# Banded attention: scores, a memory copy and the probabilities reordered; a sum of squares moved behind the second tile

### Which function is being tuned?

```python
def swa_prompt(q, k, v, sink):            # 8 blocks, each against itself and the one before
    s = jnp.einsum('nbqkgd,nbskd->nbkgqs', qb, kk) * (HEAD_DIM ** -0.5)
    p = sink_softmax(s, mask, sink)
    o = jnp.einsum('nbkgqs,nbskd->nbqkgd', p, vv)

def memory_kv(mem, g_mem, w_ck, w_cv):    # independent of the attention blocks
    mm = rmsnorm(mem, g_mem)
    mk = (mm @ w_ck)
    mv = (mm @ w_cv)

def trunk_layer(x, ...):
    h = rmsnorm(x, p['g_mix'])
    proj = h @ p['w_in']                  # the "in" products
    ...
    x = x + concat([lru_out, attn_out]) @ p['w_out']
    x = x + cross_attend(rmsnorm(x, p['g_xattn']), mk, mv, w_cq, w_co)   # the "cq" products
```

### Which lines change?

Five edits. The third chunk's ones-matmul of the norms "mix" and "xattn" goes behind the second product tile. The scores of block b + 2 are issued at the end of step b, ahead of the turning of the values, and not at the start of step b + 1 behind it. The second memory tile of a step is copied out by ScalarE, behind the step's exponentials, and not by VectorE. VectorE takes the first memory tile ahead of the rotation of the queries and keys, and forms the probabilities with no second tile ahead of them. Two waits guard the readers of the memory tiles later on.

```diff
             def plain(stage, pair0, pairs, feed, norm=None):
                 tile(stage, pair0, 0, 0, feed=feed)
                 if norm:
-                    sum_squares(norm, CH, 2 * KT)
+                    sum_squares(norm, CH[:2], 2 * KT)
                 tile(stage, pair0, 1, NC)
+                if norm:
+                    sum_chunk(norm, CH, 2, 2 * KT)
...
             def block_step(b, s, more=True, rot=True):      # TensorE
 
-                if more:
-                    scores(b + 1)
                 pe.wait_ge(p_done, b + 1)
                 turn_p(b, s, 0)
...
                 weigh(b, 1).then_inc(pv_mm, 1)
+                if rot:
+                    scores(b + 2)
                 if more:
                     turn_v(b + 1)
...
             turn_v(0)
+            scores(1)
             pe.wait_ge(memn_lo_done, 1)
...
+            def take_memory(b, s):                          # ScalarE
+                act.wait_ge(mem_mm, b * 2 + 2)
+                if s == 0:
+                    to = mem_kT[:, bass.ds(b + 1, 1), :].squeeze(1)
+                else:
+                    to = mem_v[:, 1, bass.ds(b * P - P, 2 * P)]
+                act.activation(to, ps[:, 7, 256:512], ACT.Copy).then_inc(kv_ev, 1)
+
             def block_step(b, s, more=True):
...
                 if more:
                     exps(b + 1, 1 - s)
+                take_memory(b, s)
+                if more:
                     take_v(b + 1, 1 - s)
...
-            def take_memory(b, s, j):                       # VectorE
+            def take_memory(b, s):
-                dve.wait_ge(mem_mm, b * 2 + j + 1)
+                dve.wait_ge(mem_mm, b * 2 + 1)
...
                 maxima(b + 1, 1 - s, steps)
+                take_memory(b, s)
                 if rot:
                     rope(b + 2, s, steps)
                 stage_v(b + 1)
-                for j in range(2):
-                    take_memory(b, s, j)
                 probabilities(b + 1, 1 - s, steps)
...
-            take_memory(NB - 1, 1, 0)
+            take_memory(NB - 1, 1)
...
-            take_memory(NB - 1, 1, 1)
             dve.wait_ge(s_exp, 1)
```

More of the change, by code:

```diff
@@ L906, in _ @@
             pe.wait_ge(x_tab, 16)
+            pe.wait_ge(kv_ev, 2 * NB + 1)
             pe.wait_ge(g_ev["cq"], 6 + NC * KT)
@@ L1182, in _ @@
                     hi_parts("cat", cat_tile, "g_cat", chunks=[c + 1], tiles=range(LT))
+            act.wait_ge(kv_ev, 2 * NB + 1)
             act.dma_start(t_out["mem_k"], mem_kT[:, :, :]).then_inc(stored, 16)
@@ L1611, in _ @@
             ROPE_STEPS, SWA_STEPS = 1, 5
-            def take_memory(b, s, j):
-                dve.wait_ge(mem_mm, b * 2 + j + 1)
+            def take_memory(b, s):
+                dve.wait_ge(mem_mm, b * 2 + 1)
                 if s == 0:
-                    to = mem_kT[:, bass.ds(b + j, 1), :].squeeze(1)
+                    to = mem_kT[:, bass.ds(b, 1), :].squeeze(1)
                 else:
-                    to = mem_v[:, j, bass.ds(b * P - P, 2 * P)]
+                    to = mem_v[:, 0, bass.ds(b * P - P, 2 * P)]
                 take_out(to, ps[:, 7, 256:512]).then_inc(kv_ev, 1)
```

### What does the profiler show before the change?

One profiled execution on the slowest core, in us unless ns is written; L12 is line 12 of the kernel. 1 busy time (PEld: TensorE's weight loads), 2 busy tenths in 40 slices (PEclk: granted clock), 3 DMA queues, 4 the chain that ended last, 5 costly groups with the idle time before them and its releaser, 6 DMA issues.

```text
span 2479.0 us, 35690 instructions
## 1 busy us (share of the span) xinstructions
PE 2333.8 (94%) x13994; PEld 2070.5 (84%) x13994; DVE 1431.7 (58%) x1864; ACT 444.1 (18%) x908; POOL 1029.9 (42%) x717
## 2 busy tenths in 40 slices
PE   6999999999999999688789989999999999999997
PEld 5899998999998887556578977889998999999896
DVE  7755555655555775876454324447655655565564
ACT  5111100110110416233322013231000000000002
POOL 2543443434433164546635430344434434344333
PEclk9999999999999999899889999999999999999998
DMA  4111101111010010201211134011011110110102
GB/s 142 69 40 45 47 20 51 51 51 51 34 42 26 26 43 26 97 28 58 71 55 48 34 137 170 26 59 69 21 47 51 51 51 35 50 40 28 68 0 74
DMA packets 40285, 131.89 MB, mean 53 GB/s; under 512 B 5799, under 2 KB 11047, under 8 KB 37799
## 3 DMA queue, kind: packets, MB, share of 16 engines
q1 hardware_dynamic: 37280, 127.80, 14.8%
q10 hardware_dynamic: 2951, 3.35, 0.4%
HBM read 123.33 MB, written 7.81 MB: 53 GB/s over the span
## 4 chain that ended last, share of the span: by engine, by line
PE 85%; DVE 6%; POOL 5%; ACT 3%; issue 1%; DMA 1%; POOLq 0%; SPq 0%; DVEq 0%; ACTq 0%
PE ps L552 27%; PE ps L554 26%; PE ps L553 26%; POOL w_hi L452 2%; POOL w_lo L453 1%; PE ps L961 1%; PE ps L914 1%; DVE act_lo L1315 1%; DVE rstd L1302 1%; DVE mem_raw L1544 1%; PE ps L737 1%; PE ps L578 0%; ACT sq L1003 0%; DVE y L1825 0%; ACT act_hi L1018 0%
## 5 line engine op out<-in xcount | busy, mean ns | idle before, releaser
L552 PE MATMUL ps<-act_hi,w_hi 128*128 128x288 f32 (+1 forms) x1968 | 658.0, 334 | 48.0 <-DVE act_lo L1315 34.8
L553 PE MATMUL ps<-act_lo,w_hi 128*128 128x288 f32 (+1 forms) x1968 | 653.1, 332 | 0.0
L554 PE MATMUL ps<-act_hi,w_lo 128*128 128x288 f32 (+1 forms) x1968 | 652.6, 332 | 0.0
L552 PEld LDWEIGHTS ps<-act_hi,w_hi 128*128 128x128 f32 x1968 | 377.5, 192 | 81.9 <-issue 38.6
L553 PEld LDWEIGHTS ps<-act_lo,w_hi 128*128 128x128 f32 x1968 | 377.6, 192 | 29.6
L554 PEld LDWEIGHTS ps<-act_hi,w_lo 128*128 128x128 f32 x1968 | 377.0, 192 | 29.1
L452 POOL TENSOR_TENSOR w_hi<-w_raw,ones 128x256 fp32r<-128x256 f32 x216 | 193.9, 898 | 472.2 <-PE ps L554 440.0
L1358 DVE SCALAR_TENSOR_TENSOR x<-ps,x 128x288 f32<-128x288 f32 (+1 forms) x504 | 263.6, 533 | 188.0 <-PE ps L554 172.8
L552 PE MATMUL ps<-hid_hi,dn_hi 128*128 128x288 f32 (+1 forms) x1056 | 348.7, 330 | 3.6 <-issue 3.6
L554 PE MATMUL ps<-hid_hi,dn_lo 128*128 128x288 f32 (+1 forms) x1056 | 347.7, 329 | 0.0
L553 PE MATMUL ps<-hid_lo,dn_hi 128*128 128x288 f32 (+1 forms) x1056 | 347.7, 329 | 0.0
(11 more groups left out here) (244 smaller groups left out, 2934.3 us busy)
## 6 DMA issues: line engine op xcount, KB each, us to landing
w_raw<-in_w_ffn SPq DMA_DIRECT2D x66, 512.0 KB, 3.7
w_raw<-in_w_plain SPq DMA_DIRECT2D x54, 512.0 KB, 3.6
ff_raw_up<-in_w_ffn SPq DMA_DIRECT2D x44, 512.0 KB, 4.4
ff_raw_down<-in_w_ffn SPq DMA_DIRECT2D x22, 512.0 KB, 6.4
ck_T<-in_ck SPq DMA_DIRECT2D x8, 1024.0 KB, 7.7
cv_n<-in_cv SPq DMA_DIRECT2D x8, 1024.0 KB, 4.9
x<-in_x SPq DMA_DIRECT2D x2, 1152.0 KB, 11.0
x<-in_x SPq DMA_DIRECT2D x1, 2048.0 KB, 12.0
```

The costliest lines, as they stand in the source:

```text
L552: pe.matmul(out, wh, ah, start=(first and n == 0), stop=False)
L553: pe.matmul(out, wh, al, start=False, stop=False)
L554: ins = pe.matmul(out, wl, ah, start=False, stop=end)
```

### What were the times without the change?

| | before |
|---|---|
| median of 3 runs | 2483.28 us (2482.21 to 2483.57) |
| the profiled execution | 2480.83 us, span 2479.0 us |
| TensorE matmul busy | 2333.8 us (94%) |
| VectorE busy | 1431.7 us (58%) |
| GpSimd busy | 1029.9 us (42%) |
| ScalarE busy | 444.1 us (18%) |
| mean granted TensorE clock | 0.973 of full speed |
| chain that ended last, by engine | PE 85%, DVE 6%, POOL 5%, ACT 3% |

### What was predicted before the run?

TensorE was taken to limit the "in" products, GpSimd's weight splits and the odd steps' memory tiles to pace the attention. Sums +8, attention -4 and sample tokens +5.5 gave +9.5 us, 2492.8 us; predicted 2493 us, range 2487 to 2499.

### What happened to the run time?

Slower: a run takes 0.68% more time than it did.

The changed kernel takes 2499.22 us (median of 4 runs, 2497.16 to 2501.87) against 2482.74 us of the kernel before; the ratio is 1.0068, with a 95% interval of 1.0051 to 1.0086. It is slower by 16.5 us. The profiled execution of the changed kernel took 2499.14 us, with a span of 2497.3 us, 18.3 us above the 2479.0 us of before.

What follows compares the result with a forecast made beforehand.

Steps and rivals of the forecast that it cites:

- The sums: "in" and "cq" products: third sum behind the second tile makes the third tile wait for VectorE; +8 us over both stages.
- 1 us a stage: "in" and "cq" products: TensorE is spared the wait for the first sum to be taken, an estimated 1 us saved.
- the clock: "in" and "cq" products: more than +8 us if the idle time lowers TensorE's clock; no size given.
- the forecast net of 4 us a stage: "in" and "cq" products: the waits for VectorE's late sum less the saved wait, net 4 us on each stage.
- a wait of some 5 us: Third tile: 3.4 us for third sum, first reciprocal and take-out with handovers; its second chunk waits a little more.
- The sample section: Sample tokens: ScalarE waits for the last memory tile before stores and exponentials, VectorE for the exponentials; about 5.5 us later.
- The attention: Attention: probabilities mostly fall where GpSimd waits anyway, saving 1 to 2 us in each of three odd steps; -4 us.

### Why was the prediction right in direction and short in size?

**What set the end.** The main cause of the 16.5 us is the third sum of squares behind the second tile, together with a VectorE program that takes all three sums before its first reciprocal. With the third sum alone put back the kernel took 2487.43 us, 11.8 us less than the 2499.22 us of the changed kernel. With the sum left behind the tile, but the first two chunks' reciprocals and take-outs put ahead of it on VectorE, it took 2487.76 us, 11.5 us less. The second cause is the last memory copy on ScalarE, ahead of the sample tokens' store issues and exponentials: with the sum put back and that copy moved behind them as well, the time fell by a further 6.2 us to 2481.20 us, a ratio to the kernel before of 0.9995 (0.9985 to 1.0004).

**The sums were forecast at +8 us and cost 11.8 between the medians, 10.6 in the trace.** The forecast let TensorE wait ahead of the third tile of the "in" and of the "cq" products, for VectorE's work behind the late sum. That mechanism was right: in both stages TensorE stood 2.90 us ahead of the third tile, until VectorE had taken the late sum, formed a reciprocal (1.94 us) and taken a chunk out. Two terms failed. The prediction gave back 1 us a stage for a wait that TensorE would be spared; no run shows such a wait. TensorE's timeline of the kernel before has the three ones-matmuls in one piece and the second tile at once behind them:

```profile
842.11 2.12 PE L578 MATMUL ps<-acc,ones 128*128 128x288 f32 x6 [0.44 <-DVE acc L1286]
843.85 0.51 PE L552 MATMUL ps<-act_hi,w_hi 128*128 128x288 f32 x1
```

With VectorE's order put right, the late sum gained nothing: from the take-out of the first sum to that of the third tile's second chunk the stages took 22.06 and 22.16 us, against 22.07 and 22.13 before.

And the clock was named but given no price. Over the 12 us behind the second tile TensorE's mean granted clock was 0.72 in the first stage and 0.86 in the second, where it fell some 1 us after the wait had ended; ahead of the wait it was 1.00. With six further ones-matmuls that keep TensorE busy in the wait it stayed at 1.00, and the stages between the same marks fell from 27.93 to 26.00 us and from 26.84 to 26.13 us, by 1.9 and 0.7. What is left above the kernel before, 3.9 and 4.0 us, is the wait alone. That it equals the forecast net of 4 us a stage is luck in part: the net held a wait of some 5 us, about 1 us too long, and the credit of 1 us that was not there. The clock came on top. The Trainium skill, page "TensorE: Matmul & The Clock Gate", section "What's actually happening", says that the full rate is granted on recent activity and lost in idleness, with 1.2 and 2.4 GHz as the two levels; the trace agrees, with matmuls of 288 columns 0.24 us apart behind the idle time and 0.13 us apart ahead of it.

**The sample section was forecast at +5.5 us and cost 6.2 between the medians, 7.3 in the trace.** From GpSimd's restart at the end of the last memory tile to the copy of the section's result it took 14.39 us before and 21.72 after. The wait was right: the probabilities began 6.24 us behind that restart (1225.48 less 1219.24), and 0.99 us in the kernel before, a difference of 5.25. GpSimd's and VectorE's rows, of the kernel before and then of the changed kernel:

```profile
1214.93 0.72 POOL L452 TENSOR_TENSOR w_hi<-w_raw,ones 128x256 fp32r<-128x256 f32 x1 [9.41 <-PE ps L554]
1215.92 1.12 DVE L1684 TENSOR_TENSOR ss_m<-ss_m,st 128x544 f32<-128x544 f32 x1
1229.32 0.42 DVE L1688 COPY mix<-ps 128x256 f32<-128x256 f32 x1 [11.68 <-PE ps L897]
```

```profile
1219.24 0.72 POOL L452 TENSOR_TENSOR w_hi<-w_raw,ones 128x256 fp32r<-128x256 f32 x1 [11.88 <-PE ps L554]
```

The other 2.1 us came afterwards, from the start of the probabilities to the copy of the result, 15.48 us against 13.40: TensorE had stood 5.51 us and ran at a granted 0.50 from there to the copy, where the kernel before had 0.70. That the clock is all of the 2.1 us is not shown by a run of its own.

**The attention was forecast at -4 us; that step failed, as a gain of the whole kernel.** GpSimd's splits of the memory's weights were to be free of VectorE's probabilities. The first half of the mechanism is in the rows: the probabilities left GpSimd's way, and three weight splits of 2.8 us became 0.72, which is 6.2 us. But the odd steps lengthened, and 3.7 us were left between the marks of the changed kernel's profile (138.84 to 135.10 us), 0.7 to 0.8 in the profiles of three further kernels whose steps have the same program (138.17, 138.01 and 138.00 us), and again 3.7 in that of a fourth (135.18 us). GpSimd's wait for the odd steps' tiles was 8.31, 10.52, 9.59 and 9.41 us before and 8.32, 9.81, 10.49 and 11.88 us after. The last of these is 11.88 to 12.04 us in all five kernels with the new order: TensorE came to the last step's first tile from an idle time of 2.49 us and not 1.02, and did the tile at a granted 0.50 and not 1.00. TensorE's timeline there, of the kernel before and then of the changed kernel:

```profile
1205.77 0.36 PE L552 MATMUL ps<-w_hi,memn_hi 128*128 128x256 f32 x1 [1.02 <-POOL w_lo L453]
1205.97 0.28 PE L553 MATMUL ps<-w_lo,memn_hi 128*128 128x256 f32 x1
```

```profile
1207.62 0.55 PE L552 MATMUL ps<-w_hi,memn_hi 128*128 128x256 f32 x1 [2.49 <-POOL w_lo L453]
1207.97 0.41 PE L553 MATMUL ps<-w_lo,memn_hi 128*128 128x256 f32 x1
1208.19 0.41 PE L554 MATMUL ps<-w_hi,memn_lo 128*128 128x256 f32 x1
```

The other three waits part the long profiles from the short ones: about 9.8, 10.8 and 10.8 us where the steps took 138 us, with a granted clock of 0.84, 0.74 and 0.74 over the last 10.5 us of each, and 8.3, 9.8 and 10.5 us where they took 135, with 1.00, 0.84 and 0.76. So the forecast took the time that GpSimd saves for time of the kernel, and left out that TensorE then runs more of the odd steps at the lower clock. That is read from the rows; no run held the clock up there. With the third sum put back and the last memory copy behind the exponentials, the kernel's median is 0.7 us under the kernel before, which the interval does not tell from nothing. How much of the gain a run keeps is open; the profiles show 0.7 to 3.7 us by where the clock falls.

The Trainium skill, page "SBUF — State Buffer", section "Who interferes with whom", says that a VectorE `tensor_tensor` with both inputs in SBUF contends with GpSimd's reads, through a shared port pair that it calls an exclusive lock. The trace agrees: the split that started 0.46 us behind a probability instruction of 2.66 us took 2.79 us and ended 0.59 us behind it, and 0.72 us without one. VectorE's row of the kernel before, beside GpSimd's split of 2.79 us at 1140.04 us:

```profile
1139.58 2.66 DVE L1601 TENSOR_TENSOR s_m<-s_m,st 128x2048 f32<-128x2048 f32 x1
```

By the medians, against the 2481.9 us of the kernel before in the 22 runs beside these variants, the 17.3 us of the changed kernel part into 11.8 for the sums, 6.2 for the copy and -0.7 for the rest; they add up by construction, as each is the step from one kernel to the next. The forecast of 2493 us had +8, +5.5 and -4. All three sizes erred the same way, and the upper end of the range, 2499 us, was passed by 0.2 us.

### What carries over to other kernels?

An instruction that is moved later on one engine delays all that stands behind its consumer in the other engine's program, also the work that doesn't depend on it: look for the first instruction there that waits for it, and move the independent work ahead of that wait. The same holds for a copy that is handed to an engine with spare time: its wait is paid by whatever stands behind it there. On a path that TensorE sets, a new idle time can cost twice, as the wait and as the matmuls that follow it at the lower clock: give the second a price of its own in the sum, here 1.9 and 0.7 us for waits of 2.90 us.

### What did the runs show of the hardware?

The same idle time of TensorE did not cost the same. Ahead of the first cross-attention products TensorE idled 1.90 us in both kernels, with the same program there; the products took 3.69 us in the one and 5.38 in the other. TensorE's timeline of the kernel before, and then of the changed kernel:

```profile
1458.79 3.69 PE L914 MATMUL ps<-mem_kT,xq_b 128*128 128x256 f32 x16 [1.90 <-DMA x_id<-in_ident]
```

```profile
1475.24 5.38 PE L918 MATMUL ps<-mem_kT,xq_b 128*128 128x256 f32 x16 [1.90 <-DMA x_id<-in_ident]
```

These 1.7 us are nearly all of the 1.8 us by which the changed kernel's profile was longer behind the "cq" products. Likewise the stretch from the third "in" tile to the first split of the attention took 211.1 us in two profiled executions and 213.3 to 213.8 in four. One of the four, with the third sum back in its place and the last memory copy behind the exponentials, has the program of the kernel before up to GpSimd's last wait in that stretch; the wait itself was the same (30.97 us and 30.98), so its 2.2 us lie where the programs are alike. So a stage far from a change can gain or lose some 2 us in a single execution, and a difference of that size in one trace is put down to the change only if the medians bear it out.
